# Two attention stages under one tile's fetches, one pass over w_out and w_pq, and a tail of fetches alone

### Which function is being tuned?

```python
def layer(h):                                   # prompt and sample alike
    xn  = rmsnorm(h, g_attn)
    z   = xn @ w_in
    mix = concat(mla(z), dsa(z))                # latent attention; indexer + top-k sparse attention
    h   = h + mix @ w_out                       # w_out [1024, 1024]
    return h + peer(rmsnorm(h, g_ffn))

def peer(x):                                    # 8 heads, 128 x 128 experts, 16 chosen per head
    q = (x @ w_pq).reshape(c, 8, 2, 128)        # w_pq [1024, 2048]
    s = einsum('chpd,hpkd->chpk', q, sub_keys)
    sv, si = top_k(s, 16)                       # per half
    cv, ci = top_k(all pairwise sums of sv, 16) # per head
    eid  = expert numbers of those pairs
    gate = softmax(cv)
    act  = gelu(einsum('chkd,cd->chk', u_emb[eid], x))
    return einsum('chk,chkd->cd', gate * act, v_emb[eid])
# y = rmsnorm(h, g_final); the new cache rows are outputs too
```

### What does the change do?

There are now three fetch stages. Beside tile 0's own choice of experts run slots 0 to 17, as before. The middle stage holds all that is left to compute but one piece: heads and attention of tile 1, heads and attention of tile 2, one pass over w_out and one over w_pq that serve both tiles (the w_pq product has 160 moving columns), and the choice of experts of tile 1; slots 18 to 127 are spread over it by weight. The last stage holds 160 slots: the choice of experts of tile 2, from scores kept aside by ScalarE, is spread over slots 128 to 151, and the others have nothing beside them but the final norms. Tile 0's final norm moves to six slots into that stage. The sample's pages for the indexer are fetched right after tile 1's `z`. Buffers are placed anew: the sample's copy of its rows lies in `z`, its residual in `bias_s`, and the two tiles' transposed rows and queries in `shared`.

```diff
-PRELOADED = 4
 SLOTS = [128, 128, 32]
 BASE = [sum(SLOTS[:t]) for t in range(3)]
-FRONT = 5 * W_IN + 4 * W_HEADS + 8 * W_PQ + 16 * CHOOSE
-
-SHARES = [12 * CHOOSE, FRONT + 12 + 9 * W_PROMPT, FRONT + 3 * W_INDEX + 2 * STEPS * sum(W_MID.values())]
-FIRST_SLOT = [0, EARLY, 128, 256]
+MIDDLE = (8 * W_HEADS + 12 + 9 * W_PROMPT + 3 * W_INDEX + 2 * STEPS * sum(W_MID.values()) + 5 * W_IN + 8 * W_PQ
+          + 16 * CHOOSE)
+LATE = 24
+
+SHARES = [12 * CHOOSE, MIDDLE, 16 * CHOOSE]
+FIRST_SLOT = [0, EARLY, 128, 128 + LATE]
...
-        PLACES = {(1, "out"): (0, 1, 2, 3), (1, "pq"): (0, 1, 2, 0, 1, 2, 0, 1),
-                  (2, "out"): (1, 2, 0, 3), (2, "pq"): (1, 2, 0, 1, 2, 0, 1, 2)}
-        CHUNKS = [(t, w, c) for t in (1, 2) for w, n in (("out", 4), ("pq", 8)) for c in range(n)]
+        PLACES = {"out": (1, 2, 0, 3), "pq": (1, 2, 0, 1, 2, 0, 1, 2)}
+        CHUNKS = [(w, c) for w, n in (("out", 4), ("pq", 8)) for c in range(n)]
...
-                first, end = FIRST_SLOT[self.t:self.t + 2]
-                until = first + (end - first) * self.weight // SHARES[self.t] - self.lag
+                self.log.append((self.k, w))
+                assert self.weight <= SHARES[self.k], (self.k, self.weight)
+                first, end = FIRST_SLOT[self.k:self.k + 2]
+                until = first + (end - first) * self.weight // SHARES[self.k] - self.lag
                 while self.n < until:
-                    self.slot(max(self.t - 1, 0), self.n)
+                    self.slot(0 if self.n < BASE[1] else 1, self.n)
                     self.n += 1
...
+            def wo_product(c):
+
+                bs = {t: take(pe, ("wo", c, t)) for t in (1, 2)}
+                for half in range(2):
+                    w = chunk_wait(("out", 2 * c + half))
+                    for t in (1, 2):
+                        for k in range(8):
+                            i = mm(bs[t][0:P[t], CW * half:CW * half + CW], mix_t[t][:, k, :], w[:, k, :], k == 0, k == 7)
+                        if half == 1:
+                            full(i, ("wo", c, t))
+                    if half == 0:
+                        w_even_used.send(i, ("out", 2 * c))
+                        share(W_IN)
+
+            def query_product(c):
+
+                for half in range(2):
+                    m = 2 * c + half
+                    b, w = take(pe, ("pq", m, "m")), chunk_wait(("pq", m))
+                    for j in range(2):
+                        for k in range(8):
+                            i = mm(b[:, j * 160:(j + 1) * 160], w[:, k, j * 128:(j + 1) * 128], xt_m[:, k, :], k == 0, k == 7)
+                    full(i, ("pq", m, "m"))
+                    share(W_PQ)
+                read_done(pe, ("pq", 2 * c + 1, "m"))
+                scores(c, 1, qp_m[c % 2])
+                scores(c, 2, qp_m[c % 2][:, :, 128:160])
 
...
-            for t in tiles:
-                experts.front(t)
-                if t:
-                    meet(pe)
-                heads_part(t)
-                if t < 2:
-                    if t == 0:
-                        pe.wait_ge(consts_in, CONSTS_IN)
-                    prompt(t)
-                else:
-                    meet(pe)
-                    sample()
-                    meet(pe)
-                for c in range(2):
-                    wo_product(c, t)
-                    if t:
-                        share(W_IN)
-                if t == 0:
-                    z_product(1, 2)
+            experts.stage(0)
+            heads_part(0)
+            pe.wait_ge(consts_in, CONSTS_IN)
+            prompt(0)
+            for c in range(2):
+                wo_product_of_first(c)
+            z_product(1, 2)
+            xn2_ready.wait(pe, 0)
+            transpose_x(0, "x2")
+            read_done(pe, ("x2", 0, 1))
+            for c in range(4):
+                query_product_of_first(c)
+                if c == 0:
+                    z_product(1, 3)
+            for i in range(12):
+                experts.advance(CHOOSE)
+
+            experts.stage(1)
+            heads_part(1)
+            prompt(1)
+            heads_part(2)
+            meet(pe)
+            sample()
+            meet(pe)
+            for c in range(2):
+                wo_product(c)
+                share(W_IN)
+            for t in (1, 2):
                 xn2_ready.wait(pe, t)
                 transpose_x(t, "x2")
-                if t:
-                    share(W_IN)
-                read_done(pe, ("x2", t, 1))
-                for c in range(4):
-                    query_product(c, t)
-                    if t:
-                        for i in range(4):
-                            share(CHOOSE)
-                    elif c == 0:
-                        z_product(1, 3)
-                if t == 0:
-                    for i in range(12):
-                        experts.advance(CHOOSE)
-                else:
-                    experts.rest(t - 1)
+            share(W_IN)
+            read_done(pe, ("x2", 2, 1))
+            for c in range(4):
+                query_product(c)
+                for i in range(4):
+                    share(CHOOSE)
+            experts.rest(0)
+
+            experts.stage(2)
+            for i in range(16):
+                share(CHOOSE)
+            experts.rest(1)
             experts.rest(2)
...
+            def keep_scores(c):
+
+                b = ready(act, ("sc", c, 2))
+                copy(("sc", c, 2), sc_s[c], b[0:32, :])
 
...
             def replicate(t):
 
-                if t:
+                if t == 1:
                     dve.wait_ge(dots_done, BASE[t])
                 m = WIDE if t < 2 else 32
                 for j in range(PAIR if t < 2 else 1):
                     for q in range(128 // m):
-                        i = V.tensor_copy(xr[m * q:m * q + m, j, :], xn2[m * j:m * j + m, :])
+                        o = xr[m * q:m * q + m, j, :] if t < 2 else xr_s[m * q:m * q + m, :]
+                        i = V.tensor_copy(o, xn2[t][m * j:m * j + m, :])
                 link(V, i)
 
...
+            experts.stage(1)
+            post(1)
+            prompt(1)
+            post(2)
+            meet(dve)
+            sample()
+            meet(dve)
+            dve.wait_ge(x_in[2], 32)
+            for c in range(2):
                 share(W_IN)
-                for c in range(4):
-                    share(W_PQ)
-                    share(W_PQ)
-                    b = ready(dve, ("sc", c, t))
-                    top16([b[0:n, j * 128:(j + 1) * 128] for j in range(4)], [sc[0:n, j, :] for j in range(4)],
-                          [sv[0:n, 4 * c + j, :] for j in range(4)], [si_u[0:n, 4 * c + j, :] for j in range(4)],
-                          ("sc", c, t))
-                    if t:
-                        choose(t, c, lambda: share(CHOOSE))
-                    elif c:
-                        choose(t, c, lambda: experts.advance(CHOOSE))
-                    else:
-                        choose(t, c, lambda: None)
-                        dve.wait_ge(z1_out, 16)
-                        replicate(0)
-                if t:
-                    experts.rest(t - 1)
-                    replicate(t)
-                    finish(t - 1)
+                share(W_IN)
+                for t in (1, 2):
+                    add_projection(c, t)
+            for t in (1, 2):
+                norm_h(t)
+            share(W_IN)
+            for c in range(4):
+                share(W_PQ)
+                share(W_PQ)
+                best_keys(c, 1, ready(dve, ("sc", c, 1)), ("sc", c, 1))
+                choose(1, c, lambda: share(CHOOSE))
+            experts.rest(0)
+            replicate(1)
+
+            experts.stage(2)
+            experts.rest(1, 6)
+            finish(0)
+            replicate(2)
+            for c in range(4):
+                read_done(dve, ("sc", c, 2))
+                best_keys(c, 2, sc_s[c])
+                choose(2, c, lambda: share(CHOOSE))
+            experts.rest(1)
+            experts.rest(2, 6)
+            finish(1)
...
-            chunks(1, "out", 0, 2)
             sp.wait_ge(z1_out, 16)
             ready(sp, ("pq", 0, 0))
             sp.dma_start(z[:, :], scr_z1).then_inc(z_in, 16)
             store_rows(1)
-            ready(sp, ("uv", 1))
-            sp.wait_ge(stored_z, 160)
-            chunks(1, "out", 2, 4)
             sp.wait_ge(page_ids_in, 16)
-            chunks(1, "pq", 0, 8, PRELOADED)
-            ready(sp, ("pq", 2, 1))
-            sp.wait_ge(z2_out, 64)
-            sp.dma_start(z[0:32, :], scr_z2).then_inc(z_in, 16)
-            ready(sp, ("pq", 3, 1))
+            for i in range(GB * NPG):
+                page_of.append(page_id(slice(i, i + 1)))
             index_pages(0)
             index_pages(1)
-            output(0)
-            load(x[2][0:P[2], :], inp["x_sample"].rearrange("b t d -> (b t) d"), x_in[2])
+            ready(sp, ("uv", 1))
+            sp.wait_ge(z2_out, 64)
+            sp.wait_ge(stored_z, 160)
```

(247 more changed lines are left out.)

50 lines of the change are left out of this document (4 added, 46 removed).

### What did one profiled run look like?

One profiled execution on the slowest core, in us unless ns is written; L12 is line 12 of the kernel. 1 busy time (PEld: TensorE's weight loads), 2 busy tenths in 40 slices (PEclk: granted clock), 3 DMA queues, 4 the chain that ended last, 5 costly groups with the idle time before them and its releaser, 6 DMA issues.

```text
span 1292.3 us, 13860 instructions
## 1 busy us (share of the span) xinstructions
PE 867.2 (67%) x3989; PEld 440.7 (34%) x3989; DVE 760.0 (59%) x1901; ACT 421.2 (33%) x1177; POOL 653.1 (51%) x592
## 2 busy tenths in 40 slices
PE   6998964387686786654467657736467595864566
PEld 2565650143343553331133323313233362521111
DVE  2141599766644447887555798982143349796443
ACT  1233112344544322222133545524355113232121
POOL 2000044577767546555366665653246136674773
PEclk9999996577887888788577988867678777766899
DMA  9834787799989998979689999997699979996995
GB/s 301 249 96 131 248 260 284 242 360 324 366 302 334 373 383 316 341 285 332 227 282 328 358 336 342 314 323 238 213 347 312 293 246 342 340 312 239 347 382 218
DMA packets 173565, 383.37 MB, mean 297 GB/s; under 512 B 34378, under 2 KB 88090, under 8 KB 173490
## 3 DMA queue, kind: packets, MB, share of 16 engines
q0 software_dynamic: 83952, 304.95, 65.5%
q1 hardware_dynamic: 89538, 77.54, 20.2%
HBM read 379.21 MB, written 4.91 MB: 297 GB/s over the span
## 4 chain that ended last, share of the span: by engine, by line
PE 30%; DVE 17%; DMA 13%; POOL 12%; issue 11%; SPq 10%; another core or an unknown queue 4%; ACT 3%; ACTq 0%; DVEq 0%
PE bank L424 18%; PE acc L424 9%; POOL rows L1672 6%; POOL rows L1686 6%; SPq L1777 6%; DMA rows<-in_peer_v,eid 5%; DMA rows<-in_peer_u,eid 5%; DVE rows L1246 4%; SPq L1780 3%; PE bank L427 2%; DMA ql_t<-in_w_out 2%; DVE shared L1523 2%; DVE shared L1534 2%; DVE shared L1531 1%
## 5 line engine op out<-in xcount | busy, mean ns | idle before, releaser
L1686 POOL DMA_INDIRECT rows<-in_peer_u,eid x288 | 325.4, 1130 | 371.1 <-DVE dots L1246 193.9
L424 PE MATMUL acc<-rows,spread 128*64 128x512 f32 (+1 forms) x1152 | 379.8, 745 | 172.7 <-DMA rows<-in_peer_v,eid 159.3
L1246 DVE CUSTOM_DVE_ANT_0 rows<-rows,xr 128x1024 f32<-128x1024 f32 x288 | 344.5, 1223 | 172.7 <-DMA rows<-in_peer_u,eid 155.3
L1672 POOL DMA_INDIRECT rows<-in_peer_v,eid x288 | 320.2, 1112 | 194.8 <-PE acc L424 108.9
L424 PEld LDWEIGHTS acc<-rows,spread 128*64 128x64 f32 (+1 forms) x1152 | 98.0, 160 | 391.6 <-issue 361.1
L944 ACT ACTIVATE gelus<-dots 128x2 f32<-128x2 f32 x144 | 28.9, 201 | 195.3 <-DVE dots L1246 157.6
L953 ACT ACTIVATE spread<-sel,wts 128x64 f32<-128x64 f32 (+1 forms) x288 | 83.7, 338 | 12.2 <-PE acc L424 6.6
L427 PE MATMUL bank<-ident,shared 128*128 128x128 f32 (+4 forms) x166 | 31.0, 313 | 77.8 <-DVE shared L1271 26.7
L946 ACT ACTIVATE wts<-gelus,gate 128x1 f32<-128x1 f32 x288 | 69.1, 287 | 4.7
L907 ACT ACTIVATE shared<-bank 128x512 f32<-128x512 f32 (+3 forms) x96 | 42.7, 492 | 82.0 <-PE bank L427 44.1
L427 PEld LDWEIGHTS bank<-ident,shared 128*128 128x128 f32 (+4 forms) x166 | 20.5, 160 | 104.4 <-issue 68.3
(11 more groups left out here) (219 smaller groups left out, 1203.2 us busy)
## 6 DMA issues: line engine op xcount, KB each, us to landing
wring<-in_w_pq SPq DMA_DIRECT2D x11, 1024.0 KB
rows<-in_w_in SPq DMA_DIRECT2D x3, 2048.0 KB, 16.0
z<-in_w_pq SPq DMA_DIRECT2D x6, 1024.0 KB, 5.7
rows<-in_w_pq SPq DMA_DIRECT2D x3, 2048.0 KB, 14.2
wring<-in_cache_ckv SPq DMA_DIRECT2D x40, 128.0 KB
rows<-in_peer_u,eid POOLq DMA_INDIRECT x288
rows<-in_peer_v,eid POOLq DMA_INDIRECT x288
z<-in_cache_ckv SPq DMA_DIRECT2D x24, 128.0 KB
```

The source lines that it names most:

```text
L424: return T.matmul(o, lhsT=l, rhs=r, start=start, stop=stop, skip_group_check=True)
L1246: V.tensor_tensor_reduce(out=u_ring[n % RU], in0=u_ring[n % RU], in1=xr[:, j, :], scale=1.0, scalar=0.0, op0=ALU.mult, op1=ALU.add, accum_ ...
L1672: nc.gpsimd.indirect_dma_start(out=v_ring[n % RV], out_offset=None, in_=inp["peer_v"], in_offset=bass.IndirectOffsetOnAxis(ap=eid[t][:, n ...
L1686: nc.gpsimd.indirect_dma_start(out=u_ring[n % RU], out_offset=None, in_=inp["peer_u"], in_offset=bass.IndirectOffsetOnAxis(ap=eid[t][:, j: ...
```

### How fast was the old version?

| what | value |
|---|---|
| median of the timed runs | 1300.27 us |
| the profiled execution, its own time | 1294.06 us |
| its span | 1292.3 us, mean granted TensorE clock 0.803 |
| busy: TensorE, VectorE, ScalarE, GpSimd | 867.2, 760.0, 421.2, 653.1 us |
| moved by DMA | 383.37 MB, mean 297 GB/s |
| of that by the indirect fetches' queue | 304.95 MB, 65.5% of 16 engines' span |
| dot products (L1246) | 288, 1223 ns each |
| rounds of the sample tile's top-k (L1494) | from 724.8 to 857.0 us |
| last sums read for tile 0 (L1585) | 639.3 us |

### What was expected?

The prediction took the fetches to bound the kernel from about 240 us on. It summed 240 us up to the middle, 565 us for the middle and 510 us for the last stage to 1315 us, with a range of 1250 to 1375 us.

### Faster or slower?

Change in run time: +3.1%.

The changed kernel takes 1340.16 us (median of 10 runs, 1335.11 to 1350.52) where the kernel before takes 1300.18 us (10 runs): a ratio of 1.031, 95% interval 1.0275 to 1.0344. It is slower by 40 us. The profiled execution took 1334.33 us, its span is 1332.5 us.

A forecast was written before the change was run, and what follows sets the result against it.

The forecast's parts named there:

- the sum of the middle: Middle stage: 240 to 1190 us before; about 790 us without one stage, less 225 us for 128 slots, leaves 565 us.
- the 160 us taken off for the stage that goes away: Middle: one of its projection and choice stages goes, about 160 us, so some 790 us remain.
- a start of 950 us: Middle of the kernel before, taken to run from 240 to 1190 us with 238 slots.
- The range: Whole kernel: 1250 to 1375 us around the predicted 1315 us.
- the likeliest case given: Whole kernel: slower by over 1% with 0.56, against 0.18 within 1% and 0.26 faster by over 1%.
- the fetches bound the kernel from 240 us on: From about 240 us on: DMA share 0.91, 0.97 and 0.89 beside the attention stages, little idle transfer time to be won.
- A slot alone costs 2.8 us, the last stage 510 us: Last stage: 160 slots at 2.8 us are 450 us, plus about 45 us loss and 18 us end norm, about 510 us.
- The forecast loss of 45 us at the last tile's choice: Last stage: VectorE's choice, 18 dots and tile 0's norm need some 105 us, time for twice as many slots; about 45 us lost.
- The removed pass is worth 36 us: One pass over w_out and w_pq: removing its 12.6 MB was put at about 36 us at 350 GB/s.
- The way to the other side: Attention held up by fetches nearly everywhere: middle shrinks to 490 us, time 1240 us; faster by over 1% had 0.26.

### Why the direction was right and the size too small

**The cause.** The change makes the kernel 40 us slower because less of the fetch time is covered by work. Only the first tile's slots can run beside the merged middle, since the second tile's experts are chosen at its end; 128 slots thus move to a tail with almost nothing beside them. With no slot handed out beside the stages of tiles 1 and 2 the kernel before took 1593 us, and the changed kernel with none in its middle 1533 us (one run each). So 238 slots beside the work saved 293 us before, and 110 save 193 us after. The kernel without this cover got 60 us shorter, 100 us of cover were lost: 40 us slower. The windows of the traces give the same sum:

| stretch, us | before | after |
|---|---|---|
| up to 244 us | 244 | 244 |
| own work of the attention stages, run without slots | 176 + 367 = 543 | 465 |
| what the slots beside it add | 219 (110) + 179 (128) = 398 | 109 (110) |
| end | 107 | 514 |
| sum, the span | 1292 | 1332 |

A slot, one fetch of 128 rows from each of two tables, takes 2.85 us alone (135 slots in 385 us at a DMA share of 0.97). The 128 slots that moved had added 179 us beside the sample's stage, 1.4 us each; alone they are 365 us, 186 more. The 110 slots that stayed fell from 2.0 to 1.0 us each, 110 us less, and the own work fell by 78 us. The end has 42 us besides, most of them beside the last tile's choice of experts, which moved there. 186 - 110 - 78 + 42 is 40 us. The middle has too few slots to keep the DMA busy: its DMA share is 0.80, 115 us of idle transfer time. The split between own work and slots is less sure than the sum: without slots TensorE was granted a lower clock in the sample's stage (0.62, with them 0.76) and in the middle (0.74, 0.80), and how much of the own work that is stays open.

**The step that failed is the sum of the middle: the 160 us taken off for the stage that goes away.** The forecast said that one of two projection and choice stages goes, about 160 us, and that the 128 slots which leave the middle give back 225 us more, 60 to 65% of their price alone. The own work that went away is 78 us (543 to 465), not 160: the stretch of 160 us held some 40 slots as well (80 records of dot products, two each, from 1023 to 1185 us), and these were counted again among the 128. What the slots gave back is 289 us (398 to 109), not 225, because the ones that stayed became cheaper too. The two errors, 82 us too much and 64 too little, nearly cancel; with a start of 950 us where the trace has 941 the middle came to 565 us and took 574. That it lies so near is luck: with the 160 us alone put right the forecast would have been 1397 us.

**Why +15 us was forecast and +40 measured.** The forecast was 240 us up to the middle, 565 for it and 510 for the last stage, 17 us under the 244 + 574 + 514 of the trace: 9 us in the middle, 4 in each of the others. Another 8 us are a mix of scales: the sum of stretches of a span was set against a median that lies 8 us above the span (the kernel before has a span of 1292.3 us and a median of 1300.2, the changed one 1332.5 and 1340.2). By spans the forecast was 1315 against 1292, or +23. The range held the time, slower was the likeliest case given, and the reason for it was named: fetches alone at the end, and a middle in which the DMA is underused.

**That the fetches bound the kernel from 240 us on, with little transfer time idle,** told how full the DMA was, not what a slot cost. The shares of 0.93 and 0.89 in the two stages bear it out; yet with no slot beside them the stages still took 543 of 941 us, so that a slot there cost 2.0 and 1.4 us and not the 2.85 of a slot alone.

**A slot alone costs 2.8 us, the last stage 510 us.** Right: 2.85 and 514 us. The forecast loss of 45 us at the last tile's choice is there too: the DMA was idle 38 us in 94. It is not the main cause: with the choice spread over 64 slots in place of 24 the last stage took 15 us less in the trace, and the kernel 1334.9 us in place of 1340.2.

**The removed pass is worth 36 us.** Too much, though no term of the sum by itself. With 9.7 of its 12.6 MB taken out of the kernel before, the time fell by 14 us. The trace has its gain at w_out, 13 us, and none at w_pq, where VectorE's choice of experts follows (119 of 152 us busy from 1023 to 1175 us): a transfer's share of the DMA was not its price there.

**The way to the other side**, an attention held up by fetches nearly everywhere and a middle of 490 us, is refuted in its premise: with no slot in it at all the middle takes 465 us, and the sample's attention 193 us in place of 226. In the first half of that attention VectorE's top-k binds (80 of 89 us busy), in the second SyncE's issue of page transfers, 38.5% of the chain of waits, and its loads of page numbers, 17.2%.

### What carries over to other kernels?

Work that is fetched ahead has a price beside other work and a price alone; measure both before moving it, by holding the fetches back until the stage is done (here 1.0 to 2.0 us a slot beside the attention stages, 2.85 alone). A DMA share of 0.9 does not say that the stage would shrink with the bytes: where a chain of small steps remains, removing fetches leaves idle transfer time (share 0.89 with 128 slots beside the sample's stage, 0.32 without, and still 367 of 546 us). Where a forecast takes a stage off and then its fetches, it must not count the fetches inside the stage twice; and its sum of stretches belongs beside a span, not beside a median. Merging stages also moves the point from which the next fetches are known; count how many are left without cover.

### What did the runs show of the hardware?

- A stage of many small transfers can be bound by their issue. In the second half of the sample's attention SyncE issues 128 page transfers of 64 KB, at a median of 333 to 381 ns for one issue. With no slot beside it the half takes 104 us at a DMA share of 0.33, and 56% of its chain of waits is SyncE's issue and its loads of page numbers. Three of the four groups of issues, in the changed kernel without slots in the middle (shortest, median, longest in ns):

```profile
L1846 SPq DMA_DIRECT2D wring<-in_cache_k x40: 345/345/1180, 486.2 to 562.5; - x40
L1846 SPq DMA_DIRECT2D wring<-in_cache_v x40: 345/381/1457, 486.6 to 562.9; - x40
L1846 SPq DMA_DIRECT2D z<-in_cache_k x24: 332/333/342, 478.2 to 553.4; - x24
```

- In that half the granted TensorE clock was 0.50, the lower level of 1.2 GHz, with TensorE busy 59 of 104 us; with 14 slots beside it 0.68, and in the kernel before with 24 (863 to 986 us) 0.72. Stripped of its fetches this half ran at a lower clock, which may be part of why it shrank by 9 us only; no run separates the two. It is no rule for every stage: tile 1's stage in the kernel before ran at 0.86 without its slots and at 0.79 with them.
- Indirect fetches of 4 KB rows, two rings in turn on the one core that runs, moved 367 GB/s over 320 us and 369 over 385 us, and 396 in the best window shown. The Trainium skill, "DMA: Bandwidth & Descriptors", section "Where 436 GB/s comes from", gives about 358 GB/s as what binds transfers from HBM; its section "Measured (HBM→SBUF, 128 partitions, SWDGE, issued from GpSimd)" has 425 GB/s for 16 MB with the pair's other core idle. The traces here lie between the two, so the 358 did not bind this core.
